# Differential attention: the two softmaxes added in PSUM by TensorE instead of in SBUF by VectorE

**Profiler page.** One profiled execution on the slowest core, in us unless ns is written; L12 is line 12 of the kernel. 1 busy time (PEld: TensorE's weight loads), 2 busy tenths in 40 slices (PEclk: granted clock), 3 DMA queues, 4 the chain that ended last, 5 costly groups with the idle time before them and its releaser, 6 DMA issues.

```text
span 4107.5 us, 58824 instructions
## 1 busy us (share of the span) xinstructions
PE 3591.9 (87%) x25622; PEld 2991.3 (73%) x25622; DVE 1660.7 (40%) x2588; ACT 1442.7 (35%) x2397; POOL 942.3 (23%) x439
## 2 busy tenths in 40 slices
PE   6993569999969898978899999889877788999997
PEld 5882467776758888856788888778666667888885
DVE  2005534554236777655211213521377552112125
ACT  4114334455443545334311212331366433112122
POOL 3310024434400000033312122332000333121222
PEclk9996679899969999988999999999989889999998
DMA  5110022345341011032111111222333322111112
GB/s 172 62 47 8 0 72 88 105 141 159 115 131 54 33 44 54 19 118 67 62 52 46 49 49 62 98 87 108 130 90 93 112 66 67 52 46 52 47 57 87
DMA packets 145826, 308.12 MB, mean 75 GB/s; under 512 B 14072, under 2 KB 71672, under 8 KB 144416
## 3 DMA queue, kind: packets, MB, share of 16 engines
q1 hardware_dynamic: 145568, 304.35, 22.6%
HBM read 253.93 MB, written 55.09 MB: 75 GB/s over the span
## 4 chain that ended last, share of the span: by engine, by line
PE 74%; DVE 13%; ACT 8%; issue 2%; DMA 1%; POOL 1%; SPq 0%; DVEq 0%; ACTq 0%
PE psum L480 58%; PE psum L2277 5%; PE psum L2192 1%; DVE arena_float L3274 1%; PE psum L2401 1%; DVE tmp L2808 1%; PE psum L3198 1%; ACT x_t L703 1%; PE psum L538 1%; PE psum L3177 1%; DVE rena_float L523 1%; DVE x_t L666 1%; ACT ena_float L2151 1%; PE psum L1166 1%; ACT arena_float32r L412 1%
## 5 line engine op out<-in xcount | busy, mean ns | idle before, releaser
L480 PE MATMUL psum<-arena_float32r,arena_float32r 128*128 128x512 f32 x11328 | 2634.3, 394 | 100.1 <-POOL arena_float32r L419 37.3
L480 PEld LDWEIGHTS psum<-arena_float32r,arena_float32r 128*128 128x128 f32 x11328 | 2151.6, 190 | 575.2 <-POOL arena_float32r L419 42.3
L419 POOL TENSOR_TENSOR arena_float32r<-rena_float,arena_float32r 128x1024 fp32r<-128x1024 f32 x340 | 825.1, 2430 | 1674.6 <-ACT arena_float32r L412 1674.3
L412 ACT CAST arena_float32r<-rena_float 128x1024 fp32r<-128x1024 f32 x340 | 354.1, 1044 | 589.6 <-DMA rena_float<-in_w_down 298.7
L2808 DVE TENSOR_TENSOR tmp<-tmp 128x512 f32<-128x512 f32 x128 | 103.5, 840 | 508.4 <-ACT tmp L2795 508.4
L2277 PE MATMUL psum<-rena_float,rena_float 64*64 64x64 f32 x7168 | 243.0, 230 | 33.5 <-DVE rena_float L2323 17.1
L2277 PEld LDWEIGHTS psum<-rena_float,rena_float 64*64 64x64 f32 x7168 | 235.2, 145 | 45.9 <-DVE rena_float L2323 18.1
L2795 ACT ACTIVATE tmp<-psum 128x512 f32<-128x512 f32 x128 | 71.2, 595 | 465.9 <-PE psum L480 465.9
L2856 DVE TENSOR_TENSOR x_t<-x_t,psum 128x1024 f32<-128x1024 f32 (+1 forms) x64 | 61.0, 954 | 378.5 <-PE psum L480 378.5
L2376 POOL TENSOR_TENSOR rena_float<-rena_float,const 128x512 f32<-128x512 f32 x16 | 23.7, 1479 | 507.1 <-ACT rena_float L2245 507.1
L1655 DVE SCALAR_TENSOR_TENSOR rena_float<-x_t,vec,rena_float 128x511 f32<-128x511 f32 (+1 forms) x96 | 98.2, 1037 | 92.8 <-ACT rena_float L1648 92.8
(11 more groups left out here) (305 smaller groups left out, 3530.5 us busy)
## 6 DMA issues: line engine op xcount, KB each, us to landing
rena_float<-in_w_up SPq DMA_DIRECT2D x80, 512.0 KB, 3.4
rena_float<-in_w_down SPq DMA_DIRECT2D x80, 512.0 KB, 3.5
rena_float<-in_w_in SPq DMA_DIRECT2D x32, 512.0 KB, 3.5
rena_float<-in_w_kv SPq DMA_DIRECT2D x24, 512.0 KB, 3.5
x_t<-in_x_t SPq DMA_DIRECT2D x32, 256.0 KB, 6.3
rena_float<-in_w_out SPq DMA_DIRECT2D x16, 512.0 KB, 3.4
rena_float<-in_w_ple_gate SPq DMA_DIRECT2D x16, 512.0 KB, 3.4
rena_float<-in_w_r SPq DMA_DIRECT2D x16, 512.0 KB, 4.0
```

Source lines behind the costliest of these rows:

```text
L412: ac.do.copy(self.split(i)[0], self.whole(i)).then_inc(*self.high.mark(i))
L419: po.do.tensor_tensor(low, self.whole(i), high, ALU.subtract).then_inc(*self.low.mark(i))
L480: done = pe.do.matmul(out[:, half(h if self.h is None else n % 2)], part[:, kk, cols], x[:, kk, half(h)], start=first, stop=kk == self.kt ...
```

**Starting point.**

- time, median of 3 (lowest to highest): 4102.29 us (4102.12 to 4110.01)
- the profiled execution's own time, its span: 4109.26 us, 4107.5 us
- busy over the span: TensorE, VectorE, ScalarE, GpSimd: 3591.9, 1660.7, 1442.7, 942.3 us
- attention stage, 2937 to 3220 us: TensorE, VectorE, ScalarE busy: 206.41, 213.86, 178.94 us of 283
- mean granted TensorE clock in that stage: 0.88

**Computes.**

```python
for blk in range(t // Q_BLOCK):
    q0 = blk * Q_BLOCK
    k_end = q0 + Q_BLOCK
    s = jnp.einsum('bqhd,bkhd->bhqk', qb, kb) * scale
    s = s.reshape(bsz, B_HEADS, 2, Q_BLOCK, k_end)
    s = jnp.where(allowed, s + bias[None, :, None], -jnp.inf)
    p = jax.nn.softmax(s, axis=-1)
    attn = p[:, :, 0] - lam_full * p[:, :, 1]
    o = jnp.einsum('bhqk,bkhe->bqhe', attn, vb)
    o = o * lax.rsqrt(jnp.mean(o * o, axis=-1, keepdims=True) + SUBLN_EPS)
    o = o * subln_g * (1.0 - lambda_init)
```

**Change tried.** The queries are scaled by -1/8 and the bias lines are negated, so that the scores arrive negative. VectorE takes their minimum, which serves directly as the bias of the exponential (scale -1), and ScalarE no longer waits for both maps before the first exponential. VectorE no longer adds the two maps: it makes a 128x128 diagonal that holds the ratio, and TensorE turns both maps by float32 matmuls that accumulate in PSUM, the first against the identity, the second against that diagonal. The diagonals live in a tile that is idle in this stage.

```diff
     def turn_pe(self, pe, h, b):
-        k, row = self.k, self.rows[self.at(h, b) % 3][0]
+        k, rows, diagonal = self.k, self.rows[self.at(h, b) % 3], self.diagonal[self.at(h, b) % 3]
         unit = self.turn_unit.take((h, b))
-        pe.wait_ge(*self.on_vector(("combined", h, b)))
+        pe.wait_ge(*self.on_scalar(("exp", h, b, 0)))
         pe.wait_ge(*self.turn_unit.free((h, b)))
         for j in range(b + 1):
-            done = pe.do.transpose(unit[:, j * P:(j + 1) * P], row[:, j * P:(j + 1) * P], k.ident)
+            pe.do.matmul(unit[:, j * P:(j + 1) * P], rows[0][:, j * P:(j + 1) * P], k.ident, start=j % 4 == 0, stop=False,
+                         skip_group_check=True)
+        pe.wait_ge(*self.on_vector(("diagonal", h, b)))
+        for j in range(b + 1):
+            done = pe.do.matmul(unit[:, j * P:(j + 1) * P], rows[1][:, j * P:(j + 1) * P], diagonal, start=False, stop=True,
+                                skip_group_check=True)
         done.then_inc(*k.mm.mark(("turned", h, b)))
...
-        ac.wait_ge(*self.on_vector(("ntop", h, b)))
         for s in range(2):
             row = rows[s][:, 0:self.n(b)]
-            ac.do.activation(row, row, ACT.Exp, bias=st[:, 2 + s:3 + s], accum_out=st[:, 4 + s:5 + s]).then_inc(
+            ac.wait_ge(*self.score.done((h, b, s)))
+            ac.do.activation(row, row, ACT.Exp, bias=st[:, s:s + 1], scale=-1.0, accum_out=st[:, 4 + s:5 + s]).then_inc(
                 *self.on_scalar.mark(("exp", h, b, s)))
...
-                                       scalar=-3e38, op0=ALU.add, op1=ALU.max, accum_out=st[:, s:s + 1]).then_inc(
+                                       scalar=3e38, op0=ALU.add, op1=ALU.min, accum_out=st[:, s:s + 1]).then_inc(
                 *self.score.mark((h, b, s)))
-        for s in range(2):
-            ve.wait_ge(*self.score.done((h, b, s)))
-        ve.do.tensor_scalar(st[:, 2:4], st[:, 0:2], -1.0, None, ALU.mult).then_inc(*v.mark(("ntop", h, b)))
...
         ve.do.reciprocal(inv, total).then_inc(*v.mark(("inv", h, b)))
         ve.wait_ge(*v(("inv", h, b)))
-        ve.do.scalar_tensor_tensor(out=ratio, in0=inv[:, 1:2], scalar=self.nlam, in1=total[:, 0:1], op0=ALU.mult,
-                                   op1=ALU.mult).then_inc(*v.mark(("ratio", h, b)))
-        ve.wait_ge(*v(("ratio", h, b)))
-        ve.do.scalar_tensor_tensor(out=rows[0][:, 0:n], in0=rows[1][:, 0:n], scalar=ratio, in1=rows[0][:, 0:n], op0=ALU.mult,
-                                   op1=ALU.add).then_inc(*v.mark(("combined", h, b)))
+        ve.do.scalar_tensor_tensor(out=self.diagonal[i % 3], in0=self.nlam_ident, scalar=inv[:, 1:2],
+                                   in1=total[:, 0:1].broadcast_to([P, P]), op0=ALU.mult, op1=ALU.mult).then_inc(
+            *v.mark(("diagonal", h, b)))
```

More of the change, by code:

```diff
@@ L770, in scalar @@
             ac.wait_ge(*k.mm(("line", i)))
-            ac.do.copy(self.sb[:, i * third:(i + 1) * third], k.units.view(("line", i))[0:HEADS_B, 0:third]).then_inc(
-                *k.units.mark(("line", i)))
+            ac.do.activation(self.sb[:, i * third:(i + 1) * third], k.units.view(("line", i))[0:HEADS_B, 0:third], ACT.Copy,
+                             scale=-1.0).then_inc(*k.units.mark(("line", i)))
         yield
@@ L3055, in scalar @@
                 ac.wait_ge(*proj.q_stored[n % 2](n - 2))
-            ac.do.activation(self.parts[n % 2][:, :, 0, :], tiles(self.product.view(n), 2 * P), ACT.Copy, scale=HEAD ** -0.5).then_inc(
+            ac.do.activation(self.parts[n % 2][:, :, 0, :], tiles(self.product.view(n), 2 * P), ACT.Copy, scale=-HEAD ** -0.5).then_inc(
                 *proj.query_high.mark(n))
@@ L3063, in vector @@
             ve.wait_ge(*proj.query_high(n))
-            ve.do.scalar_tensor_tensor(out=self.parts[n % 2][:, :, 1, :], in0=tiles(self.product.view(n), 2 * P), scalar=HEAD ** -0.5,
+            ve.do.scalar_tensor_tensor(out=self.parts[n % 2][:, :, 1, :], in0=tiles(self.product.view(n), 2 * P), scalar=-HEAD ** -0.5,
                                        in1=self.parts[n % 2][:, :, 0, :], op0=ALU.mult, op1=ALU.subtract).then_inc(
@@ L3088, in __init__ @@
         self.stat = [k.small[:, 8 + 8 * i:16 + 8 * i] for i in range(4)]
+        self.nlam_ident, *self.diagonal = [k.reset[:, i * P:(i + 1) * P] for i in range(4)]
         self.sums, self.rstd = k.small[:, 40:48], k.small[:, 48:56]
@@ L3258, in vector @@
         ve.do.tensor_scalar(self.nlam, self.nlam, -LAMBDA_INIT, None, ALU.add).then_inc(*v.mark("nlam"))
+        ve.wait_ge(*v("nlam"))
+        ve.do.tensor_scalar(self.nlam_ident, k.ident, self.nlam, None, ALU.mult).then_inc(*v.mark("nlam_ident"))
+        ve.wait_ge(*v("nlam_ident"))
         self.run(lambda h, b: self.scores_ve(ve, h, b), lambda h, b: self.combine_ve(ve, h, b), lambda h, b: None,
@@ L3274, in scores_ve @@
             ve.do.tensor_tensor_reduce(out=rows[s][:, 0:n], in0=self.score.view((h, b, s))[:, 0:n], in1=bias[:, T - n:T], scale=1.0,
-                                       scalar=-3e38, op0=ALU.add, op1=ALU.max, accum_out=st[:, s:s + 1]).then_inc(
+                                       scalar=3e38, op0=ALU.add, op1=ALU.min, accum_out=st[:, s:s + 1]).then_inc(
                 *self.score.mark((h, b, s)))
-        for s in range(2):
-            ve.wait_ge(*self.score.done((h, b, s)))
-        ve.do.tensor_scalar(st[:, 2:4], st[:, 0:2], -1.0, None, ALU.mult).then_inc(*v.mark(("ntop", h, b)))
     def combine_ve(self, ve, h, b):
-        v, i, n = self.on_vector, self.at(h, b), self.n(b)
-        st, rows = self.stat[i % 4], self.rows[i % 3]
-        inv, ratio, total = st[:, 0:2], st[:, 6:7], st[:, 4:6]
+        v, i = self.on_vector, self.at(h, b)
+        st = self.stat[i % 4]
+        inv, total = st[:, 0:2], st[:, 4:6]
         ve.wait_ge(*self.on_scalar(("exp", h, b, 1)))
@@ L3328, in scores_po @@
             po.wait_ge(*self.window_in[h % 2](h))
-            po.do.memset(self.bias[h % 2][0:C, T - C:T], NEG).then_inc(*self.on_pool.mark(("bias", h)))
+            po.do.memset(self.bias[h % 2][0:C, T - C:T], -NEG).then_inc(*self.on_pool.mark(("bias", h)))
     def o_ready(self, i):
```

**Outcome.** New time over old: 1.0089, so slower.

| | before | after |
|---|---|---|
| time, median (lowest to highest) | 4106.15 us (4102.12 to 4113.30), 4 runs | 4144.62 us (4138.57 to 4145.87), 4 runs |
| ratio to before, 95% interval | | 1.0089 (1.0069 to 1.0108) |
| profiled execution, its span | 4107.5 us | 4136.8 us |
| TensorE busy over the span | 3591.9 us | 3665.7 us |
| VectorE busy over the span | 1660.7 us | 1610.3 us |

The kernel became 0.9% slower, 38.5 us by the medians. The attention stage alone grew by 35.1 us between the two profiles. The spans differ by less, 29.3 us, mainly because the stage happened to start 7.5 us earlier in the profile after; the four runs of the kernel before lie 11 us apart by themselves, so a few microseconds between two single profiles mean nothing.

What follows compares the result with a forecast made beforehand. TensorE was to bound the attention stage: about 36.3 us busy plus 3.4 us of wait make some 39.7 us a head, 5.5 more, 44 us over eight heads, giving 4146 us, range 4120 to 4172.

Steps and rivals of the forecast that it cites:

- TensorE becomes the limit: Attention stage: 36 transposes a head (4.4 us) become 144 records (about 16.2 us), 11.8 us more, exceeding the 34.2 us head.
- The forecast's way to the other side: Attention turns: an identity matmul costs one record; TensorE gains only 4.4 us per head, head about 32.2 us, 4086 us.
- TensorE's total: Attention head: TensorE's busy 26.1 us become about 38, or about 36.3 if the slow-clock stretches vanish.
- The wait ahead of the output's turn: End of an attention head: 4.2 us, hanging on small operations with two engine changes; 3.4 us of it left.
- The other waits: Ahead of the blocks' turns in a head: given no term of their own in the forecast.
- VectorE: right: Attention head: VectorE drops the addition, ratio and negated maximum, adds eight diagonals, and loses some 7 us.
- The sum: Attention stage: a head takes some 39.7 us, 5.5 more; over eight heads 44 us.

**Why the prediction was right, and where a size was off.**

The main cause: the change replaces 36 transposes a head, one record of TensorE each, by 72 float32 matmuls of two records each. TensorE, busy for 25.6 of 34.7 us a head before, is busy for 35.3 of 38.9 after, and of its idle time in six heads (21.5 us) 21.2 us are one wait ahead of the turn of the head's output. With the order, the waits and the number of matmuls of the changed kernel kept, but the turn done in float32r (one record a matmul), the kernel took 4106.82 us, 0.9992 of the kernel before, where the change as it stands takes 1.0089 of it. With the second map's matmuls left out and everything else kept it took 4097.43 us, 0.9976. Half of the records gone, either way, takes the loss away.

- **That TensorE becomes the limit: right.** The forecast said that 36 transposes at about 0.12 us become 144 records at about 0.11 us, 11.8 us more a head. The records ran at 0.112 us (16 in 1.79 us), 16.1 us a head for the 144, against the 16.2 forecast. The forecast's way to the other side, one record a matmul, did not come about; and where it was brought about, by float32r, the kernel came out level at 4106.82 us and not at the 4086 that the forecast gave it. The Trainium skill says, in "FP8 and Floating Point Precision", section "TensorE Precision Notes", that true FP32 takes four passes through the array; this trace shows two records for each float32 matmul (576 for 288), which would fit if a record held two passes; no run here shows the passes themselves.
- **TensorE's total: this term was mis-sized.** The forecast gave 38 us a head, or 36.3 if the stretches at a low clock vanish, and went on with 36.3. Measured were 35.3 on the mean of six heads, and 34.2 in the two heads whose granted clock was 1.00 throughout: the low stretches did not all vanish, and the total was still smaller. Its start, 26.1 us, was that of a 35 us stretch, where a head has 25.6. And the clock gave back more than the 1.7 us allowed for it: the old 25.6 us were run at a mean granted clock of 0.89 and would be some 22.8 at 1.00, by an estimate from these two figures; 11.8 more is 34.6, which is what was measured to within half a microsecond. The mean clock rose to 0.97.
- **The wait ahead of the output's turn: the size was near, the reason was not.** 3.4 us were left of 4.2; 3.54 were measured, in all heads but the last (3.66). The forecast hung this wait on a chain of small operations with two engine changes, and gave no reason for the 0.8 us it took off. In the profile after, that chain is done (with VectorE's scaling of the head's output) 1.2 us before the turn begins; only in the last head does it end the wait. What ends it elsewhere is ScalarE's copy of the next head's second block, which frees the one turned unit, and which stands behind two loads of function tables and two exponentials. From the first of these loads to the turn it is 4.73 to 4.74 us in every kernel that was run, the last head aside; the wait is shorter after because TensorE has eight records for that block's turn where it had two. That 3.4 came so near is luck.
- **The other waits: right in silence.** The forecast took TensorE's busy time and this one wait as the whole head, so it assumed that the waits ahead of the blocks' turns vanish. They did: 29.2 us over six heads before, 0.2 after.
- **VectorE: right, and worth nothing once TensorE paces.** It was to lose some 7 us a head and lost 6.5 (26.9 to 20.4).
- **The sum:** 36.3 and 3.4 gave 39.7 us a head against 34.2, and so 44 us for eight heads. Measured were 38.9 against 34.7, 4.2 a head; the old head was taken from the regular ones, while two of six were longer (36.1 and 35.4 us). The stage grew by 35.1 us and the kernel by 38.5. That 4146 us met 4144.62 so closely is partly luck: the median of before moved from 4102.29 to 4106.15 us with one more run, and the difference was overstated by about 5 us.
- **What the forecast left without a price: the negated scores.** They alone made the kernel faster, 4095.83 us, 0.9974 of the kernel before, by cutting TensorE's idle time in six heads from 54.6 to 41.0 us with its work unchanged: the exponentials wait less for VectorE (57.5 us over the stage, 88.7 before), and so the copy that frees TensorE's turned unit, behind them in ScalarE's queue, can come earlier. That gain is inside the measured loss: moving the addition to TensorE costs about 1.0089 / 0.9974, 1.2% or some 47 us, of which the negated scores pay some 11 by their ratio. Which of their pieces pays (no negated maximum any more, or the exponential that starts one map earlier) was not taken apart.

**What to carry to other kernels.**

Before work is moved to the engine with idle time, count the records that it becomes there, by type: here a float32 matmul was two where a transpose of the same tile was one, and the addition moved to TensorE cost 6.5 us a head (38.9 against 32.4) against the same kernel with VectorE's addition and the transposes put back. Add the engine's busy time of one period to the waits that can't move; if that exceeds the period, the freed time of the other engine is lost. A change of two parts should be timed in its parts: the half that helped was hidden by the one that hurt.

**What the runs showed of the hardware.**

In the kernel after, the turn of a head's output follows the same 3.54 us wait seven times, and took 1.94 us in three of them and 1.06 to 1.07 in four. The windows view shows the granted clock (the last column but two): first a head where it fell, from the wait on, then one where it didn't, with the wait as its first line.

```profile
3133.88:3137.40 3.52, 0.00 (x1) 0.01 (x1) 2.28 (x6) 3.48 (x10) 0.00 (x0) 0.98 0.69 215
3137.42:3139.36 1.94, 1.94 (x9) 1.94 (x10) 0.00 (x0) 0.16 (x2) 0.00 (x0) 0.50 0.09 30
3139.36:3143.20 3.84, 3.84 (x25) 3.56 (x25) 3.29 (x7) 1.65 (x5) 0.00 (x0) 0.83 0.00 0
```

```profile
3172.94:3176.46 3.52, 0.00 (x1) 0.01 (x1) 2.28 (x6) 3.48 (x10) 0.00 (x0) 1.00 0.57 203
3176.48:3177.50 1.02, 1.02 (x9) 1.02 (x10) 0.00 (x0) 0.16 (x2) 0.00 (x0) 1.00 0.15 48
```

At 0.50 the engine runs at its lower level, 1.2 GHz, and the eight transposes take nearly twice as long; at 1.00 it runs at 2.4 GHz. A fast turn doesn't mean that the clock kept its level: in two of the four heads it fell about a microsecond later, as behind the turn that began at 3098.30:

```profile
3099.30:3103.00 3.70, 3.70 (x17) 3.38 (x16) 3.28 (x7) 1.54 (x3) 0.00 (x0) 0.56 0.00 0
```

So five of the seven heads have a stretch at the lower level and two have none. The wait, the work before it and the work after it are the same, so these runs don't show what decides. Of the six heads between the seven turns, the two that kept 1.00 took 37.9 us, and four took 39.1 to 40.4. In the kernel before, all seven of these turns took 1.94 us.

The wait itself is set by ScalarE. Its rows in the timeline, with the scaling of the output (L3315, then L3323), the copy that ends the wait, and the turn; first of the kernel before, then of the kernel after:

```profile
3083.98 1.28 ACT L3245 ACT_TABLE_LOAD   x1
3085.50 1.28 ACT L3226 ACT_TABLE_LOAD   x1
3087.06 1.22 DVE L3315 TENSOR_TENSOR rena_float<-rena_float,small 128x1024 f32<-128x1024 f32 x1
3088.22 0.35 ACT L3234 COPY arena_float<-psum 128x256 f32<-128x256 f32 x1
```

```profile
3171.74 1.28 ACT L3255 ACT_TABLE_LOAD   x1
3173.27 1.28 ACT L3236 ACT_TABLE_LOAD   x1
3174.04 1.22 DVE L3323 TENSOR_TENSOR rena_float<-rena_float,small 128x1024 f32<-128x1024 f32 x1
3175.99 0.35 ACT L3244 COPY arena_float<-psum 128x256 f32<-128x256 f32 x1
3176.48 1.07 PE L3220 MATMUL psum<-const,rena_float 128*128 128x128 f32 x8 [3.54 <-ACT arena_float L3244]
```

The first load stands ahead of the square root, the second ahead of the exponential that follows it, each of 1.28 us once a head. From the first load to the turn it is 4.74 us in both (before, this turn began at 3088.72), and 4.73 to 4.74 in all heads but the last of all six kernels. What TensorE does in that time comes out of the wait: 4.2 us are left with two records for the turn of the next head's second block (the kernel before, and the negated scores alone), 3.98 to 4.01 with four (the turn in float32r, the second map left out, or identity matmuls in the kernel before), 3.54 with eight (the kernel after). What another order of ScalarE's queue would give was not run.

A float32 matmul that accumulates in PSUM against a diagonal is no dearer than one against the identity: 275 to 278 ns a record for the one and 280 to 284 for the other, and 16 records in 1.79 us for both.
